# Strassen's scheme, one level, on six weight tiles of a decoder layer's front

**Profiler page.** One profiled execution on the slowest core, in us unless ns is written; L12 is line 12 of the kernel. 1 busy time (PEld: TensorE's weight loads), 2 busy tenths in 40 slices (PEclk: granted clock), 3 DMA queues, 4 the chain that ended last, 5 costly groups with the idle time before them and its releaser, 6 DMA issues.

```text
span 720.0 us, 8260 instructions
## 1 busy us (share of the span) xinstructions
PE 592.3 (82%) x3511; PEld 329.3 (46%) x3511; DVE 151.7 (21%) x433; ACT 94.6 (13%) x208; POOL 7.6 (1%) x19
## 2 busy tenths in 40 slices
PE   6999999999999999996956749578495594956985
PEld 5875568744885565443413314134142241423431
DVE  2466364012012034111101011010110101101111
ACT  2122113101112112110001000010000000101012
POOL 0000000000000000000000000000000000000000
PEclk9999999999999999999889779798798887979899
DMA  9999252420951947999999999999999999999992
GB/s 304 386 389 242 76 176 73 170 109 0 345 220 49 431 181 258 426 425 429 425 429 427 425 430 425 431 424 430 427 426 428 429 426 429 428 426 423 421 402 108
DMA packets 39784, 239.55 MB, mean 333 GB/s; under 512 B 4815, under 2 KB 7236, under 8 KB 26820
## 3 DMA queue, kind: packets, MB, share of 16 engines
q1 hardware_dynamic: 38316, 237.51, 81.1%
q10 hardware_dynamic: 1432, 1.51, 0.9%
HBM read 237.76 MB, written 1.25 MB: 332 GB/s over the span
## 4 chain that ended last, share of the span: by engine, by line
PE 59%; DMA 34%; SPq 3%; issue 1%; DVE 1%; ACT 0%; POOL 0%; POOLq 0%; DVEq 0%; ACTq 0%
DMA ring<-in_w_exp_up_dram 21%; PE bank L1303 15%; PE bank L1289 12%; PE bank L669 9%; DMA arena<-in_w_exp_up_dram 9%; PE bank L650 4%; DMA arena<-in_w_exp_down_dram 4%; PE bank L705 4%; PE bank L727 4%; SPq L425 3%; PE bank L1277 2%; PE bank L1363 2%; PE bank L1531 1%; PE bank L1511 1%; PE bank L1327 1%
## 5 line engine op out<-in xcount | busy, mean ns | idle before, releaser
L669 PE MATMUL bank<-ring,arena 128*32 128x512 f32 x608 | 137.4, 691 | 54.7 <-DMA arena<-in_w_exp_up_dram 36.9
L669 PE MATMUL bank<-arena 128*32 128x512 f32 x416 | 120.6, 706 | 51.6 <-DMA ring<-in_w_exp_up_dram 37.6
L1303 PE MATMUL bank<-ring,arena 128*128 128x512 f32 (+2 forms) x272 | 111.9, 568 | 0.0
L1289 PE MATMUL bank<-arena,ring 128*128 128x256 f32 x384 | 84.4, 380 | 0.4 <-DVEq L1609 0.4
L669 PEld LDWEIGHTS bank<-ring,arena 128*32 128x32 f32 x608 | 34.3, 125 | 99.0 <-issue 99.0
L963 DVE TENSOR_TENSOR arena<-bank,arena 128x256 f32<-128x256 f32 x32 | 13.6, 425 | 309.7 <-PE bank L650 309.7
L1289 PEld LDWEIGHTS bank<-arena,ring 128*128 128x128 f32 x384 | 72.4, 190 | 11.3 <-issue 1.1
L669 PEld LDWEIGHTS bank<-arena 128*32 128x32 f32 x416 | 29.5, 127 | 104.6 <-issue 102.1
L1303 PEld LDWEIGHTS bank<-ring,arena 128*128 128x128 f32 x272 | 50.1, 190 | 56.3 <-issue 54.2
L650 PEld LDWEIGHTS bank<-arena 128*128 128x128 f32 x512 | 58.5, 192 | 14.1 <-issue 13.4
L650 PE MATMUL bank<-arena 128*128 128x64 f32 x512 | 61.0, 277 | 0.0
(11 more groups left out here) (214 smaller groups left out, 385.7 us busy)
## 6 DMA issues: line engine op xcount, KB each, us to landing
ring<-in_w_exp_up_dram SPq DMA_DIRECT2D x17, 2048.0 KB, 38.4
ring<-in_w_exp_gate_dram SPq DMA_DIRECT2D x15, 2048.0 KB, 35.9
arena<-in_w_exp_gate_dram SPq DMA_DIRECT2D x13, 2048.0 KB, 34.7
ring<-in_w_exp_down_dram SPq DMA_DIRECT2D x13, 2048.0 KB, 31.9
arena<-in_w_exp_down_dram SPq DMA_DIRECT2D x13, 2048.0 KB, 30.8
arena<-in_w_exp_up_dram SPq DMA_DIRECT2D x12, 2048.0 KB, 38.4
ring<-in_w_in_dram SPq DMA_DIRECT2D x5, 2048.0 KB, 15.3
arena<-in_w_exp_down_dram SPq DMA_DIRECT2D x7, 1024.0 KB, 23.7
```

What stands on the lines that cost most here:

```text
L669: mm = nc.tensor.matmul(bank[6][32 * j:32 * j + 32, :], xe[:, k, SLOTS * e:SLOTS * (e + 1)], w[j][:, (k % 4) * 512:(k % 4 + 1) * 512], sta ...
L1289: mm = nc.tensor.matmul(b[:, c * 256:(c + 1) * 256], w[:, k, c0 + c * 128:c0 + (c + 1) * 128], src[:, k, :], start=(k == 0), stop=(k == KD ...
L1303: mm = nc.tensor.matmul(b[:, 0:cols.stop - cols.start], src[:, k, t * P:(t + 1) * P], w[:, k, cols], start=(k == 0), stop=(k == KD - 1))
```

**Starting point.**

| | us |
|---|---|
| median of three launches | 720.27 (719.3 to 723.55) |
| the profiled launch, its own time | 721.75 |
| its span in the trace | 720.0 |
| TensorE busy | 592.3 (82%) |
| VectorE busy | 151.7 (21%) |
| ScalarE busy | 94.6 (13%) |
| DMA mean over the span | 333 GB/s |
| granted TensorE clock, mean | 0.925 of full speed |

**Reference program.**

```python
proj = rmsnorm(x, norm_mix) @ w_in
...
mix = jnp.concatenate([out_a, hb], axis=-1)
x = x + mix @ w_out                      # 1024 x 1024
hc = rmsnorm(x, norm_cross)
hm = rmsnorm(mem, norm_mem)
cq = hc @ w_cq                           # 1024 x 1024
ck = hm @ w_ck
cv = hm @ w_cv                           # 1024 x 1024
... softmax attention of cq on ck and cv, 4 heads of 256, gives co
x = x + co @ w_co
hz = rmsnorm(x, norm_moe)
... router: top 2 of 32 experts
y = y + comb[:, e:e+1] * ((silu(hz @ w_gate[e]) * (hz @ w_up[e])) @ w_down[e])
out = rmsnorm(x + y, norm_final)
```

**Modification.** Each of the six tiles is cut in quarters: two blocks of 512 rows by two of 256 columns; the activations likewise, in two blocks of 512 features by two of 128 tokens. Seven products of quarters (the Winograd form of Strassen's scheme) take the place of eight. The weights need four sums of quarters for each tile (S), the activations four for each of three inputs (T); VectorE makes them all, adds or subtracts the products into their places in SBUF (cv, x and cqT), and in part PSUM adds them up. For tiles 8, 9, 10 and 13 a product is four matmuls with 256 columns moving, for 11 and 12 it is eight with 128 moving. ScalarE emptied the banks of four of these tiles (8, 11, 12, 13); VectorE now empties all six tiles' banks. The sums take arena space, so that the expert matrix 0 is now loaded when the last product of tile 13 is done.

```diff
@@ -54,12 +54,28 @@
-    act U12 tA1a tA1b U13 tA1c tA1d    dve hb1T    act U14 oA1 U15    dve U19 U20 U21    act cT0a cT0b
-    dve U22    act U16    dve cT1a    act cT1b    U23 U24 U25 U26 sX0a sX0b sX1a sX1b U17 U18 TX0 TX1 TX2 TX3
-    oX0 oX1 oX2 oX3    dve U27 U28 U29    act zT0a zT0b    dve logit0    act zT1a    dve U30 U31
+    act U12 tA1a tA1b U13 tA1c tA1d    dve hb1T    act U14 oA1
+    dve F8P1 F8P2 F8P6 F8P5 F9P1 F10P1 F9P2 F10P2 F9P6 F10P6 F9P7 F10P7 F9P4 F10P4 F9P5 F10P5 F9P3 F10P3
+    act cT0a cT0b    dve F8P7 F8P4 F8P3 cT1a    act cT1b
+    dve F11P1 F12P1 F11P2 F12P2 F11P6 F12P6 F11P7 F12P7 F11P4 F12P4 F11P5 F12P5 F11P3 F12P3
+    act sX0a sX0b sX1a sX1b    dve F13P1 F13P2 F13P6 F13P5 F13P7 F13P4 F13P3
+    act TX0 TX1 TX2 TX3 oX0 oX1 oX2 oX3    dve U27 U28 U29    act zT0a zT0b    dve logit0    act zT1a    dve U30 U31
...
+SEVEN = {8: (3, 2), 9: (0, 2), 10: (1, 5), 11: (0, 2), 12: (1, 4), 13: (0, 2)}
+for q_, (chain_, other_) in SEVEN.items():
+    FIXED_BANK.update({f"F{q_}P{i_}": chain_ if i_ in (1, 6, 7) else other_ for i_ in range(1, 8)})
+FIXED_BANK.update({"F8P5": 4, "F8P3": 4, "F13P2": 1, "F13P4": 1})
+ORDER_OF_SUMS = """
+    hmT1 hmT3 hmT2 hmT4    8S1 8S3 8S2 8S4    9S1 9S3 9S2 9S4    mixT1 mixT3 mixT2 mixT4    10S1 10S3 10S2 10S4
+    11S1 11S3 11S2    12S1 12S3 12S2 12S4    11S4    crossT1 crossT3 crossT2 crossT4    13S1 13S3 13S2 13S4""".split()
...
-LAST_UNIT = ["VG", "U1", "U3", "U5", "U8", "U10", "U12", "U14", "U16", "U21", "U22", "U24", "U26", "U18", "U29", "U31"]
+LAST_UNIT = ["VG", "U1", "U3", "U5", "U8", "U10", "U12", "U14",
+             "F8P3", "F9P3", "F10P3", "F11P3", "F12P3", "F13P3", "U29", "U31"]
...
+        sums_T = {name: c3(f, 4) for name, f in (("hm", y_f), ("mix", PT_f), ("cross", xn_f))}
+        homes = {8: (Z_f[:, 1024:2048], Z_f[:, 0:1024], hvo_f[:, 2048:3072]),
+                 9: (u_f[:, 0:1024], u_f[:, 1024:2048], hvo_f[:, 3072:4096]),
+                 10: (T_f[:, 1024:2048], T_f[:, 0:1024], qkv_f[:, 0:1024]),
+                 11: (Z_f[:, 1024:2048], Z_f[:, 0:1024], hvo_f[:, 3072:4096]),
+                 12: (T_f[:, 0:1024], qkv_f[:, 1024:2048], T_f[:, 1024:2048]),
+                 13: (qkv_f[:, 1024:2048], qkv_f[:, 0:1024], hvo_f[:, 3072:4096])}
...
-        s_left = sem("s_left")
+        s_sums = sem("s_sums")
+        def quarter_of(q, n, k):
+            return ring[q % RING][:, 4 * k:4 * k + 4, 256 * n:256 * n + 256]
+        def sum_S(q, i):
+            return quarter_of(q, 1, 0) if i == 3 else c3(homes[q][{1: 0, 2: 1, 4: 2}[i]], 4)
+        def sum_T(name, i):
+            return c3(sums_T[name][:, i - 1, :], 4)
+        def source(q):
+            return {8: "hm", 13: "hm", 9: "mix", 10: "mix"}.get(q, "cross"), hmT if q in (8, 13) else hT
...
         def moe_sync(sp):
-            for i, q in ((1, 10), (2, 11), (3, 12), (4, 13), (5, 13), (6, 13), (7, None), (8, 14), (9, 15)):
+            for i, q in ((1, 10), (2, 11), (3, 12), (0, 13), (4, 13), (5, 13), (6, 13), (7, None), (8, 14), (9, 15)):
                 if q is None:
...
-                if q == 13:
-                    sp.wait_ge(s_left, 1)
-                    load(sp, 0)
...
-            unit(15, cv[:, 0, 0:512])
...
-            unit(16, cv[:, 1, 0:512])
...
-            for i in range(4):
-                unit(23 + i, cqT[:, 2 * i:2 * i + 2, :])
-                if i % 2:
-                    unit_done()
...
-            unit(17, cv[:, 0, 512:1024])
-            unit(18, cv[:, 1, 512:1024])
-            unit_done()
...
-            unit_N(15, 8, 0, hmT)
+            def summed(name):
+                pe.wait_ge(s_sums, ORDER_OF_SUMS.index(name) + 1)
+            def product(q, i):
+                w, (name, x_) = slot(q), source(q)
+                S, T = {3: 4, 5: 1, 6: 2, 7: 3}.get(i), {4: 4, 5: 1, 6: 2, 7: 3}.get(i)
+                plain_w, plain_x = {1: (0, 0), 2: (0, 1), 4: (1, 1)}.get(i), {1: (0, 0), 2: (1, 0), 3: (1, 1)}.get(i)
+                if S:
+                    summed(f"{q}S{S}")
+                    W = sum_S(q, S)
+                else:
+                    W = quarter_of(q, *plain_w)
+                if T:
+                    summed(f"{name}T{T}")
+                    X = sum_T(name, T)
+                else:
+                    k, t = plain_x
+                    X = x_[:, 4 * k:4 * k + 4, t * P:(t + 1) * P]
+                    if name == "cross" and t:
+                        pe.wait_ge(s_hc_act, 3)
+                b = open_job(f"F{q}P{i}")
+                fresh = i in (1, 2, 4, 5)
+                if name == "cross":
+                    for c in range(2):
+                        for k in range(4):
+                            mm = nc.tensor.matmul(b[:, c * P:(c + 1) * P], W[:, k, c * P:(c + 1) * P], X[:, k, :],
+                                                  start=(fresh and c == 0 and k == 0), stop=(k == 3), skip_group_check=True)
+                else:
+                    for k in range(4):
+                        mm = nc.tensor.matmul(b[:, 0:256], X[:, k, :], W[:, k, :], start=(fresh and k == 0), stop=(k == 3),
+                                              skip_group_check=True)
+                close_job(f"F{q}P{i}", mm)
+            for i in (1, 2, 6, 5):
+                product(8, i)
             pe.wait_ge(s_mixA, 2)
             pe.wait_ge(s_mixB, 2)
             def c_transposes(t):
@@ -1489,20 +1555,20 @@
...
-            unit_N(19, 9, 0, hT)
-            unit_N(20, 10, 0, hT)
-            unit_N(21, 9, 1, hT)
+            for i in (1, 2, 6, 7, 4, 5, 3):
+                for q in (9, 10):
+                    product(q, i)
             c_transposes(0)
-            unit_N(22, 10, 1, hT)
-            unit_N(16, 8, 1, hmT)
+            for i in (7, 4, 3):
+                product(8, i)
             c_transposes(1)
-            pe.wait_ge(s_hc, 1)
             pe.wait_ge(s_hc_act, 2)
-            for i, (q, c) in enumerate(((11, 0), (11, 256), (12, 0), (12, 256))):
-                unit_T(23 + i, q, c, hT, late={} if i else {4: (s_hc_act, 3)})
+            for i in (1, 2, 6, 7, 4, 5, 3):
+                for q in (11, 12):
+                    product(q, i)
             for t in range(NT):
                 for half in range(2):
-                    pe.wait_ge(s_unit, 6 if t else 5 + half)
+                    taken(pe, f"F{11 + half}P{3 if t else 4}", "dve")
                     name = f"sX{t}{'ab'[half]}"
                     b = open_job(name)
                     for g in range(2):
@@ -1511,8 +1577,8 @@
                             mm = nc.tensor.matmul(b[:, g * 256:(g + 1) * 256], cqT[:, 2 * h + c, t * P:(t + 1) * P],
                                                   ckT[:, 2 * h + c, :], start=(c == 0), stop=(c == 1))
                     close_job(name, mm)
-            unit_N(17, 13, 0, hmT)
-            unit_N(18, 13, 1, hmT)
+            for i in (1, 2, 6, 5, 7, 4, 3):
+                product(13, i)
             for i in range(4):
                 j, hp = i % 2, i // 2
@@ -1520,7 +1586,7 @@
                     pe.wait_ge(s_cpn, 2)
                 transposes(f"TX{i}", [Z_f[:, (t * 4 + 2 * hp + g) * 256 + j * P:(t * 4 + 2 * hp + g) * 256 + (j + 1) * P]
                                       for g in range(2) for t in range(NT)])
-            pe.wait_ge(s_unit, 7)
+            taken(pe, "F13P3", "dve")
...
-
+            sums_done = []
+            def summed(name, out_, a, b_, op):
+                assert ORDER_OF_SUMS[len(sums_done)] == name
+                sums_done.append(name)
+                did(V.tensor_tensor(out_, a, b_, op), s_sums)
+                settle()
+            def sum_S_of(q, *which):
+                dve.wait_ge(s_ring[q % RING], 16 * (q // RING + 1))
+                for i in which:
+                    a, b_, op = {1: (quarter_of(q, 1, 0), quarter_of(q, 1, 1), ALU.add),
+                                 3: (quarter_of(q, 0, 0), quarter_of(q, 1, 0), ALU.subtract),
+                                 2: (sum_S(q, 1), quarter_of(q, 0, 0), ALU.subtract),
+                                 4: (quarter_of(q, 0, 1), sum_S(q, 2), ALU.subtract)}[i]
+                    summed(f"{q}S{i}", sum_S(q, i), a, b_, op)
+            def sum_T_of(name, x_, *which):
+                def part(k, t):
+                    return x_[:, 4 * k:4 * k + 4, t * P:(t + 1) * P]
+                for i in which:
+                    a, b_ = {1: (part(0, 1), part(0, 0)), 3: (part(1, 1), part(0, 1)),
+                             2: (part(1, 1), sum_T(name, 1)), 4: (sum_T(name, 2), part(1, 0))}[i]
+                    summed(f"{name}T{i}", sum_T(name, i), a, b_, ALU.subtract)
+            def result(q, c, t):
+                if q in (11, 12):
+                    return cqT[:, 4 * (q - 11) + 2 * c:4 * (q - 11) + 2 * c + 2, t * P:(t + 1) * P]
+                lo = 256 * c + 512 * (q in (10, 13))
+                return (cv if q in (8, 13) else x_sb)[:, t, lo:lo + 256]
```

(111 more changed lines are left out.)

**Forecast.** TensorE was taken to bound the front, with DMA full afterwards: 9.8 us saved, about 2 and 1 us lost to VectorE, front 6.5 us earlier. 720.3 - 6.5 gives about 714; predicted 714.2 us, range 711.0 to 719.5.

**Outcome.** New time over old: 0.9961, so close to no change.

The changed kernel took 719.34 us (median of 20 launches, 716.85 to 721.02), the kernel before 722.57 us (20 launches, 718.74 to 725.56): a ratio of 0.9961, 95% interval 0.9945 to 0.9976. That is 2.8 us faster by the ratio and 3.2 by the medians; the forecast was 6.1 us (714.2 against 720.3), with 6.5 in its sum. The profiled launch took 720.24 us, with a span of 718.5.

What follows compares the result with a forecast made beforehand.

Steps and rivals of the forecast that it cites:

- What the shapes save: TensorE in the front: seven products for eight save about 1.6 us on each of six tiles, 9.8 us in all.
- What VectorE costs: Added sums and results, some 60 us with gaps, mostly hide; about 2 us lost in tile 8, 1 us in tiles 9 and 10.
- A front that ends earlier moves the end by the same amount: Expert weights keep DMA full from about 282 us to the end, so the front's 6.5 us should reach the end.
- Load of expert matrix 0: This 2 MB, 4.9 us load, now after tile 13, fits in DMA idle time; its data aren't needed before the experts.

Runs made afterwards that it cites:

- before, no wait: The kernel before, unedited, in one of two further traced launches: 720.01 us.
- before, long wait: The kernel before, unedited, in the other of two further traced launches: 724.89 us.
- changed, again: The changed kernel run again with no edit, as yardstick for the other runs: 718.15 us, ratio 0.9945.
- changed, first result out earlier: The changed kernel with VectorE emptying tile 8's first product after one sum of tile 9, not four: 719.07 us, ratio 0.9950.
- changed, narrow sums: The changed kernel with 17 of the 24 weight sums made over a quarter of their width: 713.55 us, ratio 0.9879.

**Why the gain was half of the forecast.**

The forecast was 714.2 us, 6.1 less than 720.3; measured were 719.34 us, 3.2 less than 722.57. The six weight tiles' part of the front (from the first record of w_cv's first half to the first of w_co) is called the front here.

**What the shapes save: right, with two small errors that cancel.** The forecast took 9.8 us off TensorE, from seven products in place of eight at the usual time for each column. In a kernel that makes 17 of the 24 weight sums over a quarter of their width, so that TensorE never waits for them, the front was 10.1 us shorter. Only 9.3 us of that are the records; the other 0.8 are gaps at the transposes between the tiles, which became shorter and which the forecast hadn't counted. That the sum came out so near is luck. Records with 128 columns moving came every 0.112 us, against 0.217 for 256 columns, so the narrower shape of the w_cq tiles lost 3%.

**What VectorE costs: right in its size, and half clock was left out.** The forecast was that VectorE, with some 60 us more to do, keeps up mostly, and loses 3 us to stalls, 2 of them ahead of the third product and 1 in the pass over the two w_out tiles. It has 54.4 us more. The new work is 57.6 us (29.4 for sums of weights, 8.3 for sums of activations, 19.9 for results, of which there are 48 and not the 49 of the forecast), and about 2.8 us go, four additions of 0.69 us with which the kernel before took out the w_out tiles. The stalls cost 94.35 - 91.17 = 3.2 us: TensorE waits 1.97 us ahead of the third product, and from there to the last of the w_out tiles it takes 28.7 us in place of 27.6, another 1. So the front was forecast to end 6.5 us earlier, and was 6.95 us shorter in the launches whose TensorE kept its clock. In one traced launch the stall of 1.97 us was followed by records at half clock (mean grant 0.66 from 145 to 150 us), 5.38 us for what takes 3.69 otherwise, and 5.3 us were left of the gain. The Trainium skill says under "TensorE: Matmul & The Clock Gate", Part 1: The HAM clock gate, that the clock is set by how busy TensorE has been recently, and that the moment at which it changes varies from run to run. The traces agree, with the same stall once followed by half clock and twice not. Taking the first result out after one sum of the next tile and not after four only moved the stall, 2.14 us ahead of the third products of the w_out tiles, and won nothing (719.07 against 718.15 us). With less work for VectorE the stalls went, so that its amount of work sets them, not that one place in its order.

**A front that ends earlier moves the end by the same amount: this is the step that failed.** The argument was that DMA is full from 282 us on. That held: the expert weights moved at 427 GB/s in both kernels, and in the five traced launches with a shorter front the combine ahead of the last group started earlier by what the front had ended earlier, less 0.0 to 0.6 us (the combine at 693.04 and not 699.92 us for a front that ended at 232.90 and not 240.03). But behind that combine, at the very end, TensorE passes a branch over code that is never entered. There it stood idle for 3.35 to 3.62 us in all five of these launches, and then ran the last group of expert matmuls at half clock for a part of the time or all of it, 4.13 to 5.35 us and not 2.79. In the kernel before it sometimes doesn't: three traced launches waited 0, 2.60 and 3.58 us, and of its 63 timed launches 26 lie around 719.4 us and 37 around 724.3. The forecast took 720.3 us, a median of three of which two were short, and took a front's gain off it. The changed kernel has no short launches: its 32 timed launches with the branch took 716.2 to 721.4 us, those without it 711.9 to 715.1. Where both kernels are compared with the wait, the forecast's sum holds: 724.89 us for the launch of before that waited 3.58 us, less 6.95, is 717.9, and the changed kernel's launch with a wait of 3.55 us and full clock in its front took 717.5.

**The main cause, shown.** The missing part of the gain was lost in the wait at this branch and the half clock behind it, which the changed kernel has in all its traced launches, and by its times in the others too, and the kernel before in a part of them. With the branch left out of both kernels, the kernel before took 719.79 us with no long launch among 12, and the changed kernel 714.06 us. The gap is 5.7 us by the medians and 6.1 by the means, where with the branch it was 3.2 and 2.9 (in a second measurement, 5.0 and 4.0). Between the two traced launches without the branch it is 6.6 us at the end for 6.95 us in the front. So the gain was there in the front, and 2 to 3 us of it by the means were lost at the branch. The size fits: 26 of 63 launches of before are short by about 4.9 us, 2.0 us in the mean. The rest, between 5.7 and 6.95, fits the launches with half clock in the front, though only one of the six was traced: four took 713.9 to 715.1 us with a mean granted clock of 0.920 to 0.922, two 711.9 and 712.4 with 0.924 and 0.923.

**How the branch costs time: seen in the traces; why not in every launch: open.** The idle time is put down to issue, and it is gone with the branch while the weights are the same, so that it wasn't the weights which TensorE waited for. With the branch the trace has one packet of instructions more than without it. The queue for instructions (packets, MB, share) in the kernel before, with the branch and then without it:

```profile
q8 instruction: 29, 0.48, 0.3%
```

```profile
q8 instruction: 28, 0.46, 0.3%
```

The time at which the first packet behind the start of the combine comes (16 KB, about 1.07 us long) goes with the wait. Starts in us, all with the branch:

| launch | combine | packet | last group | idle before it |
|---|---|---|---|---|
| before, no wait | 700.86 | 701.26 | 704.46 | 0 |
| before, first trace | 699.92 | 703.50 | 706.19 | 2.60 |
| before, long wait | 700.35 | 704.88 | 707.61 | 3.58 |
| changed, first trace | 696.22 | 700.54 | 703.24 | 3.35 |
| changed, again | 693.04 | 697.53 | 700.26 | 3.55 |
| changed, first result out earlier | 693.84 | 698.29 | 701.02 | 3.51 |
| before, 8 of the 16 matmuls of tile 8 left out | 693.44 | 698.04 | 700.74 | 3.62 |
| changed, narrow sums | 690.67 | 695.20 | 697.93 | 3.59 |

In the seven launches that waited, the last group starts 2.69 to 2.73 us after the packet, however late the packet is. In the one that didn't wait, the packet came 0.40 us after the start of the combine and not 3.58 to 4.60, and TensorE went straight on behind the combine. Without the branch the first packet behind the combine starts at 705.23 us in the kernel before and at 701.50 in the changed one, when the last group has long begun (703.33 and 696.69). So the trace fits a last group that is held until its instructions have come, though it doesn't name the engine that a packet is for. The Trainium skill says in "Runtime: NRT & Kernel Launch", Instruction fetch mechanics, that "Branching breaks sequential prefetch" and that a taken branch to code outside the pages at hand waits for a DMA fetch. The packet and the wait agree with that. What stays open is why the packet was early in one launch of before and late in every other one traced with the branch. It isn't the place of the code alone, as the three traces of before are of one program, and no run moved that place alone. So it isn't shown either that the changed kernel must always wait, only that it did in what was measured.

**Load of expert matrix 0: right.** It was forecast that the idle time of DMA takes up this load, which the change puts behind the last product of the front. No run tests it alone, but nothing was lost by it: the last loads of weights were issued 4.9 us earlier than before (670.71 against 675.59 us) in a launch whose front ended 4.3 us earlier.

**What to carry to other kernels.**

Seven products for eight paid in float32 because TensorE's time went by columns and VectorE was idle; count the sums at VectorE's measured time and the place where the first result is taken out, and expect the sum of its work, not one wait, to be the limit. Before a gain is carried from an early stage to the end, look at several launches of the kernel before: if its times lie in clusters, find the wait that makes them, as a change may settle it one way. A branch over code that is never entered looks free in the source; here it cost up to 3.6 us of idle TensorE, and half clock behind it.

**What was not expected of the hardware.**

- A branch over unused code held TensorE for 0, 2.60 or 3.58 us in three launches of the same kernel. Where it waited, in this kernel and in the others, its next matmul started 2.69 to 2.73 us after a packet of instructions.
- An idle time of 1.97 us was followed by half clock in one launch (16 records in 5.38 us) and by full clock in two others (3.69 us). After 3.35 us or more the next group had half clock for a part of its time or all of it (six of six launches: 4.13 to 5.35 us for 2.79), and after 2.60 us it had not, in the one launch that shows it.
- In the first 20 us the same code let one launch reach tile 8 about 1 us later than another. The 16 records that start at 10.9 us took 4.85 us in one launch of the changed kernel and 3.82 in another, and the first stayed about 1 us behind from there on.
